# HGRN chunk scores with the queries stationary on four column strips

## The chip, the cores and the metric

One Trainium2 chip; the kernel runs on all eight of its cores, each owning 128 of the 1024 tokens. The metric is the device time of the slowest core in microseconds. The engines are TensorE (PE in the rows, its weight loads PEld), VectorE (DVE), ScalarE (ACT), GpSimd (POOL) and SyncE (SP, which issues the DMAs).

## What is computed

One decoder block: a combined projection feeds four token mixers (forgetting attention "FoX", Mamba-2, GLA, HGRN2), then an output projection, cross attention over 256 memory tokens, and a gated MLP. The change touches HGRN2, which is a gated linear attention:

```
q_dec = q * exp(g_cs);  k_inv = k * exp(-g_cs)          # g_cs: running sum of log decay
att   = where(causal, einsum('bnihd,bnjhd->bnhij', q_dec, k_inv), 0.0)
o     = einsum('bnhij,bnjhv->bnihv', att, v)
o     = o + einsum('bnihd,bnhdv->bnihv', q_dec, s_in)   # state that enters the chunk
o     = rms_norm(o, o_norm);  return o * silu(g)
```

## The kernel before

Every core computes keys and values of all tokens, then the state that enters its own 128 tokens, and from there works on its 128 tokens alone. The stretch that matters is `pe_mixers`, `dve_mixers` and `act_mixers`, in which the four mixers are finished one after the other. Each engine has its own instruction list, written out by hand; a list runs in order, and engines wait for each other on named counters.

TensorE's list in this stretch is a chain of small steps, and between them stand **kv units**. A kv unit is one sixteenth of the cross-attention's memory keys and values: 24 matmuls of 256 columns (L1772 to L1774; each 32-bit product is done as three products of rounded halves). The units don't depend on the mixers. The table `FILL` says how many stand ahead of each step, so they are what TensorE does while other engines work. GpSimd prepares a unit's weights with two long instructions (`w_hi` L1459, `w_lo` L1461), into one of two buffers; it starts unit u+2 when TensorE has finished unit u. I number the units 0, 1, 2, ...; in the rows unit 2 is the one at 231 us.

The steps around the change, in TensorE's order: `scores(0,0)`, `scores(0,1)` (FoX logits of two heads in batches of key tiles, L592), `h_att` (HGRN scores, L629), `scores(0,2)`, unit 2, `h_out` (HGRN output, L634 to L646), unit 3, `y_ms(0)` (sum of squares for HGRN's norm, L696), `max_turned(0)` (FoX column maxima turned by TensorE, L599), unit 4, `g_att` (GLA scores, L653), unit 5, `max_rows(0)` (row maxima broadcast, L605), `g_out` (GLA output, from L634 again), `scores(1,0)` (the next two FoX heads, L592).

`h_att` is 16 matmuls: for each of two feature tiles `f` and eight chunks `n` of 16 queries, a stationary 128x128 block of keys (`HKN`, features by keys) meets 32 moving columns (`HQX`, 16 queries of two heads, each head's features zeroed in the other's columns). The result stands with the keys on the partitions, as `h_out` wants it.

VectorE's list: `biased(0,0)` and `biased(0,1)` (L961, FoX logits out of PSUM, with a bias), the causal mask on the HGRN scores (L1031, four instructions that wait for `att`), `biased(0,2)` (L966), `key_max(0)` (L976 to L978, maxima over keys, three instructions that read and write SBUF alone), `finish(0)` (HGRN's norm and gate, L1016 and L1023), GLA's mask (L1041), `row_max(0)` (L982, after `max_turned`), `shifted(0)` (L988, after `max_rows`). `scores(0,2)` waits until `biased(0,0)` has emptied its PSUM banks; `max_turned(0)` waits for `key_max(0)`; `max_rows(0)` waits for `row_max(0)`.

SyncE's list loads weight tiles into a ring of six slots, each load waiting until the slot's old tile has been used.

Of the kernel before, what the change touches and what calls it, by code (L numbers as in the profile page):

```python
# [17 lines left out]
F32 = mybir.dt.float32  # L18
# [6 lines left out]
P = 128  # L25
D = 1024
T = 1024
# [25 lines left out]

FILL = {"keys": 1, "states": 1, "h_att": 0, "h_out": 1, "h_ms": 1, "g_att": 1, "g_out": 1, "g_ms": 1, "s_att": 1, "s_out": 1, "s_ms": 1,
        "fox_rows": 1, "fox_v": 1, "fox_ms": 1, "q_norm": 1, "probs": 2, "probs2": 0}
BATCHES = ((0, 3), (3, 6), (6, 8))

# [85 lines left out]

def build_program(nc):
    dram = lambda n, s: nc.dram_tensor(n, s, F32, kind="ExternalInput").ap()
    place_d = dram("place", (P, P))
    xT, xown, wall = dram("xT", (KT, P, T)), dram("xown", (P, KT, NX)), dram("wall", (R_END - KT, P, T))
    par_d, const_d, valid_d = (dram("par", (P, N_PAR)), dram("consts", (P, N_CONST)),  # L150
                                     dram("valid", (64, T)))
# [2 lines left out]
    with ExitStack() as ctx:  # L154
# [61 lines left out]
        take = over(X_AT)  # L216
        MTH, MTL = take("mem_hi", [P, KT, N_MEM], F32R), take("mem_lo", [P, KT, N_MEM], F32R)
        take("unused", [P, 2, T])
        KM, SX = take("mem_k", [P, KT, N_MEM]), take("probs", [P, 2, T])
        TMP, RM = take("tmp", [P, 4, NO]), take("mem_rstd", [P, N_MEM])  # L220
        TOK_AT = X_AT + 5 * 2 * TB + 4 * (4 * NO + N_MEM)
# [237 lines left out]
        def pe_mixers(pe, split_matmuls):  # L459
# [163 lines left out]
            def h_att():  # L623
                pe.wait_ge(E("att_ready"), 1)
                pe.wait_ge(E("h_kn"), 2 * NH)
                for f in range(2):
                    for n in range(NH):
                        at = 32 * (NH * f + n)
                        mm = pe.matmul(PS[2][:, at:at + 32], HKN[:, f, n, :], HQX[:, f, n, :, :], start=True, stop=True)  # L629
                mm.then_inc(E("att"), 1)  # L630

            def read_out(bank, at, s2, sb, q):
# [2 lines left out]
                pe.matmul(bank[:, at + 1:at + NO], sb, q[:, 1:NO], start=True, stop=False, skip_group_check=True)  # L635

            def h_out():
                pe.wait_ge(E("att_m"), 1)
                pe.wait_ge(E("h_qe"), 1)
                for f in range(2):  # L640
                    for hh in range(2):
                        r = slice(64 * hh, 64 * hh + 64)
                        read_out(PS[3][r, :], NO * f, HS2[r, f, :], HSB[r, f, :], ow(f"hq{f}")[r, :])
                    for hh in range(2):
                        r, at = slice(64 * hh, 64 * hh + 64), P * f + 64 * hh
                        mm = pe.matmul(PS[3][r, NO * f + 2:NO * f + NO], VT[:, 2, NPT, at:at + 64], HATT[:, 2 * f + hh, :],  # L646
                                       start=False, stop=True, skip_group_check=True)
                mm.then_inc(E("y_mm"), 1)
# [5 lines left out]
                mm.then_inc(E("att"), 1)  # L654

            def g_out():
                pe.wait_ge(E("att_m"), 2)
# [16 lines left out]
                mm.then_inc(E("att"), 1)  # L674

            def s_out():
                pe.wait_ge(E("att_m"), 3)
                pe.wait_ge(E("s_ce"), 1)
                for g in range(2):
                    for hh in range(2):  # L680
                        h, r, o = 2 * g + hh, slice(64 * g, 64 * g + 64), slice(64 * hh, 64 * hh + 64)
                        read_out(PS[3][o, :], NO * g, SS2[r, hh, :], SSB[r, hh, :], CE[r, h, :])
                    for hh in range(2):
                        h, o = 2 * g + hh, slice(64 * hh, 64 * hh + 64)
                        mm = pe.matmul(PS[3][o, NO * g + 2:NO * g + NO], XDT[:, 64 * h:64 * h + 64], DD[:, h, :],
                                       start=False, stop=True, skip_group_check=True)
# [12 lines left out]
            kv("states")  # L699
            scores(0, 0)  # L700
            scores(0, 1)
            kv("h_att")
            h_att()
            scores(0, 2)
            kv("h_out")
            h_out()
            kv("h_ms")
            y_ms(0)
            max_turned(0)
            kv("g_att")  # L710
            pe.wait_ge(E("y_ln"), 1)
            g_att()
# [152 lines left out]
        def dve_mixers(dve, link):  # L865
# [160 lines left out]
            biased(0, 1)  # L1026

            dve.wait_ge(E("att"), 1)
            for f in range(2):
                for hh in range(2):  # L1030
                    ins = dve.tensor_tensor(HATT[:, 2 * f + hh, :].rearrange("p (n c) -> p n c", c=CH_HGRN),  # L1031
                                            PS[2][:, 256 * f:256 * f + 256].rearrange("p (n h c) -> p n h c", h=2, c=CH_HGRN)[:, :, hh, :],
                                            MC.rearrange("p (n c) -> p n c", c=CH_HGRN), ALU.mult)
                    link(ins) if f + hh < 2 else ins.then_inc(E("att_m"), 1)
            biased(0, 2)
            key_max(0)
            finish(0)
            dve.wait_ge(E("att"), 2)
# [6 lines left out]
            biased(1, 0)  # L1045
            finish(1)
            biased(1, 1)
            dve.wait_ge(E("att"), 3)
# [338 lines left out]
        @block.sync  # L1387
        def _(sp):
            x_tiles = [ring_of_x(k) for k in range(KT)]

            def weight_tile(i):

                return (None, 1, 2, None, None, 0)[i] if i < 6 else i - KT

            def freed(i):

                if i in x_tiles:
                    sp.wait_ge(E("sm_mm"), x_tiles.index(i) + 1)
                    sp.wait_ge(E("x_lo"), x_tiles.index(i) + 2)
                    sp.wait_ge(E("x_sq"), x_tiles.index(i) + 1)  # L1400
                elif i < R_OWN:
                    sp.wait_ge(*w_split(weight_tile(i)))
                elif i < R_V:
                    sp.wait_ge(E("w_used"), i - R_OWN + 1)
                elif i < R_MEM:
                    sp.wait_ge(*w_split(W_V + i - R_V))
                elif i < R_KV:
                    sp.wait_ge(E("m_lo"), KT // 2 * (i - R_MEM + 1))
                    sp.wait_ge(E("m_sq"), i - R_MEM + 1)
                elif i < R_OUT:  # L1410
                    sp.wait_ge(*w_split(W_KV + i - R_KV))
                elif R_KV_LATE <= i < R_O:
                    sp.wait_ge(*w_split(W_KV + N_KV + i - R_O))
                elif i < R_DOWN:
                    sp.wait_ge(E("w_used"), NW + i - R_OUT + 1 - (KV_LATE if i >= R_O else 0))
                else:
                    sp.wait_ge(*down_split(i - R_DOWN))

            sp.dma_start(RING[:, 0, 0:512], xT[0][:, 0:512]).then_inc(E("first_x"), 16)
            sp.dma_start(RING[:, 1:3, 0:256], wall[1:3].rearrange("n p c -> p n c")[:, :, 0:256]).then_inc(E("first_w"), 16)  # L1420
            for i in (0, 5, 3, 1, 2, 4, *range(6, R_END)):
                s, _, before = place(i)
                if before is None:

                    sp.wait_ge(E("o_mm"), KT)
                elif before >= 0:
                    freed(before)
                src = xT[x_tiles.index(i)] if i in x_tiles else wall[weight_tile(i)]
                c0, c1 = {0: (512, T), 1: (256, T), 2: (256, T), 5: (0, 256)}.get(i, (0, T))
                sp.dma_start(slot(i)[:, c0:c1], src[:, c0:c1]).then_inc(loaded[s], 16)  # L1430
                if i == x_tiles[-1] + 1:
                    sp.dma_start(PLACE[:], place_d).then_inc(E("inputs"), 16)
                    sp.dma_start(PAR[:, KT:N_PAR], par_d[:, KT:N_PAR]).then_inc(E("inputs"), 16)
                    sp.dma_start(XR[:], xown).then_inc(E("inputs"), 16)
# [544 lines left out]
```

## Time and profile before

| | us |
|---|---|
| median of 3 runs (503.09 to 545.73) | 503.96 |
| the profiled execution | 503.09 |
| span of its slowest core (core 3; cores 481.8 to 501.3) | 501.3 |
| TensorE busy, share of that span | 96% |
| VectorE / ScalarE / GpSimd busy | 57% / 32% / 24% |

The profile is of one execution on its slowest core. Rows of a timeline begin with the start and the length in us; "x16" is a count of instructions, and the brackets hold idle time of the engine just ahead of the row and what ended it. "PEclk" is the granted TensorE clock as a share of 2.4 GHz. Matmuls overlap, so the length of a TensorE row is more than the time it holds the queue: the step from one row's start to the next row's start is what a step costs.

### The profile page before, as it was taken

How to read it: one execution, taken by the hardware profiler on the slowest of the kernel's cores; microseconds unless marked ns; L12 is line 12 of the kernel's file. 1: busy time of each engine (PE TensorE's matmuls, PEld its weight loads, DVE VectorE, ACT ScalarE, POOL GpSimd, SP SyncE). 2: the span in 40 equal slices, each digit the busy share in tenths (PEclk: the TensorE clock that was granted, in tenths of full speed). 3: DMA queues.
4: the chain of work that ended last, by engine and by line, in shares of the span. 5: the costliest groups of instructions: out<-in, count | busy, mean ns of one | idle time of the engine just before them, and what ended most of it. 6: DMA issues, size and time to landing. Idle time of an engine off the chain costs nothing.

```text
span 501.3 us, 8330 instructions; the slowest of 8 cores (481.8 to 501.3 us)
## 1 busy us (share of the span) xinstructions
PE 480.9 (96%) x3442; PEld 431.1 (86%) x3442; DVE 283.6 (57%) x532; ACT 161.4 (32%) x298; POOL 122.6 (24%) x90
## 2 busy tenths in 40 slices
PE   4999999999999999999998999998999999989996
PEld 2666788889899999988986899968999999989885
DVE  3783899982444005597466444562245555587773
ACT  5741534322054025460131333332131111102662
POOL 0045043300523222432866211610200000091000
PEclk9999999999999999997999999998888888877888
DMA  7795011108921121411323158831999888886931
GB/s 204 235 312 191 1 42 44 42 1 247 266 75 43 43 68 47 139 45 43 119 93 126 43 151 272 269 108 39 290 339 328 269 239 253 238 252 184 315 112 42
DMA packets 22165, 77.32 MB, mean 154 GB/s; under 512 B 2606, under 2 KB 3248, under 8 KB 22128
## 3 DMA queue, kind: packets, MB, share of 16 engines
q1 hardware_dynamic: 21952, 76.79, 49.6%
q8 instruction: 27, 0.44, 0.4%
q14 instruction: 10, 0.08, 0.0%
q10 hardware_dynamic: 144, 0.00, 0.0%
q0 software_dynamic: 32, 0.00, 0.0%
HBM read 76.26 MB, written 0.52 MB: 153 GB/s over the span
## 4 chain that ended last, share of the span: by engine, by line
PE 88%; DVE 6%; DMA 2%; issue 1%; ACT 1%; SPq 1%; DVEq 0%; ACTq 0%
PE psum L1172 17%; PE psum L1772 15%; PE psum L1774 15%; PE psum L1773 15%; PE psum L1083 8%; PE psum L1855 4%; DMA ring<-xT 2%; PE psum L618 1%; PE psum L1158 1%; PE psum L1140 1%; PE psum L1097 1%; PE psum L406 1%; PE psum L592 1%; DVE g_qx L950 1%; PE psum L1792 1%
## 5 line engine op out<-in xcount | busy, mean ns | idle before, releaser
L1459 POOL TENSOR_SCALAR w_hi<-ring 128x1024 fp32r<-128x1024 f32 x28 | 31.3, 1117 | 195.8 <-PE psum L1774 119.5
L1461 POOL TENSOR_TENSOR w_lo<-ring,w_hi 128x1024 fp32r<-128x1024 f32 x28 | 70.3, 2512 | 2.3
L1772 PE MATMUL psum<-x_hi,w_hi 128*128 128x512 f32 x128 | 52.7, 411 | 8.1 <-DVE w_lo L1603 7.4
L1172 PE MATMUL psum<-gained,more_ring 128*128 128x128 f32 (+1 forms) x384 | 53.7, 313 | 2.0 <-DVEq L1343 2.0
L1172 PEld LDWEIGHTS psum<-gained,more_ring 128*128 128x128 f32 x384 | 53.0, 228 | 2.2 <-DVEq L1343 2.2
L1772 PE MATMUL psum<-w_hi,x_hi 128*128 128x256 f32 x192 | 54.2, 282 | 0.0
L1773 PE MATMUL psum<-w_lo,x_hi 128*128 128x256 f32 x192 | 53.6, 279 | 0.0
L1774 PE MATMUL psum<-w_hi,x_lo 128*128 128x256 f32 x192 | 53.6, 279 | 0.0
L1774 PE MATMUL psum<-x_hi,w_lo 128*128 128x512 f32 x128 | 51.1, 399 | 0.0
L1773 PE MATMUL psum<-x_lo,w_hi 128*128 128x512 f32 x128 | 51.1, 399 | 0.0
L1172 PE MATMUL psum<-gained,ring 128*128 128x130 f32 (+1 forms) x320 | 43.4, 308 | 0.0
L1172 PEld LDWEIGHTS psum<-gained,ring 128*128 128x128 f32 x320 | 43.0, 223 | 0.0
L1772 PEld LDWEIGHTS psum<-x_hi,w_hi 128*128 128x128 f32 x128 | 24.4, 190 | 18.0 <-DVE w_lo L1603 7.4
L1772 PEld LDWEIGHTS psum<-w_hi,x_hi 128*128 128x128 f32 x192 | 36.1, 188 | 0.3 <-issue 0.2
L1773 PEld LDWEIGHTS psum<-w_lo,x_hi 128*128 128x128 f32 x192 | 36.1, 188 | 0.3 <-issue 0.2
L1774 PEld LDWEIGHTS psum<-w_hi,x_lo 128*128 128x128 f32 x192 | 36.1, 188 | 0.0
L1774 PEld LDWEIGHTS psum<-x_hi,w_lo 128*128 128x128 f32 x128 | 24.3, 190 | 5.9
L1773 PEld LDWEIGHTS psum<-x_lo,w_hi 128*128 128x128 f32 x128 | 24.4, 191 | 5.6 <-issue 0.2
L386 DVE SCALAR_TENSOR_TENSOR mem_lo<-ring,params,mem_hi 128x256 fp32r<-128x256 f32 x8 | 5.8, 797 | 30.6 <-ACT mem_hi L313 30.6
L1374 POOL TENSOR_SCALAR down_hi<-ring 128x1024 fp32r<-128x1024 f32 x4 | 4.3, 1074 | 75.6 <-DMA ring<-wall 75.6
L1261 ACT ACTIVATE conv<-gate,params 128x128 f32<-128x128 f32 x22 | 10.9, 494 | 36.4 <-DVE gate L1340 36.4
L1855 PE MATMUL psum<-x_gain,ring 128*128 128x130 f32 (+1 forms) x192 | 21.8, 275 | 0.0
(356 smaller groups left out, 960.5 us busy)
## 6 DMA issues: line engine op xcount, KB each, us to landing
ring<-wall SPq DMA_DIRECT2D x96, 512.0 KB, 5.5
more_ring<-wall SPq DMA_DIRECT2D x36, 512.0 KB, 6.2
ring<-xT SPq DMA_DIRECT2D x7, 512.0 KB, 6.7
ring<-wall SPq DMA_DIRECT2D x2, 384.0 KB, 8.6
const<-consts SPq DMA_DIRECT2D x1, 646.5 KB, 11.1
x_own<-xown SPq DMA_DIRECT2D x1, 532.0 KB, 9.3
ring<-xT SPq DMA_DIRECT2D x2, 256.0 KB, 4.5
out<-out_sb SPq DMA_DIRECT2D x2, 256.0 KB, 2.4
```

What stands on the lines that cost most here:

```text
L386: dve.scalar_tensor_tensor(MTL[:, k, :], quad(slot(R_MEM + j))[:, c, :], par(P_MEM, k), MTH[:, k, :].bitcast(F32), ALU.mult, ALU.subtract)\
L406: mm = pe.matmul(PS[4 + j], B64, KSQ[:, j // 2, 512 * (j % 2):512 * (j % 2) + 512], start=True, stop=True)
L592: mm = pe.matmul(score_bank(i, hh)[:, at:at + NO], K[r, p, P * t:P * t + P], ow(f"fq{p}")[r, :], start=True, stop=True)
L1083: mm = pe.matmul(tail_bank(n)[:, 0:NO], weights(ring + n)[:, k, :], rhs(k), start=i == 0, stop=i == KT - 1)
L1172: mm = pe.matmul(tail_bank(i)[:, 0:NO - c0], weights(R_UP + i)[:, k, :], HX[:, k, c0:NO], start=k == 0, stop=k == KT - 1)
L1261: act.activation(FY[:, f % 2, 0:OWN], FG[:, f % 2, 2:NO], ACT.Identity, scale=PAR[:, P_FW.start + 3 * f + 2:P_FW.start + 3 * f + 3], bias= ...
L1459: pool.tensor_scalar(hi, slot(ring), 1.0, 1.0, ALU.mult, ALU.mult).then_inc(E("w_rounded"), 1)
L1461: pool.tensor_tensor(lo, slot(ring), hi.bitcast(F32), ALU.subtract).then_inc(E("w_split"), 1)
L1772: pe.matmul(out, hi_w, hi_x, start=first, stop=False, **form)
L1773: pe.matmul(out, hi_w, lo_x, start=False, stop=False, **form)
L1774: return pe.matmul(out, lo_w, hi_x, start=False, stop=last, **form)
L1855: mm = pe.matmul(own_bank(m)[:, 0:n], weights(R_OWN + m)[:, k, :], XO[:, k, lead:NX], start=k == 0, stop=k == KT - 1)
```

## The change

`h_att` swaps its operands: the 32 query columns become stationary and the 128 keys move. Chunk n = 4b + s goes to partitions 32s to 32s+31 (column strip s of the array) at columns 128(2f + b) of the bank. Sixteen matmuls as before. The scores now stand with the queries on the partitions. VectorE masks them with one instruction over 512 columns into a new SBUF tile `ATQ`, with a mask `MQ` that SyncE loads from DRAM (128 KB) behind weight tile `R_KV + 8`. A new TensorE step `h_turned` transposes the four 128x128 blocks back into the same bank, and VectorE copies them into `HATT` with two instructions, in place of the four masking ones. `h_out` therefore waits for `att_m` 2, and the later counts rise by one.

In `FILL`, `h_att` goes from 0 to 1 and `g_out` from 1 to 0; the place of the `h_att` unit moves behind `scores(0,2)`, ahead of `h_turned`; and `max_turned(0)` moves from behind `y_ms(0)` to right behind `h_out`.

```diff
-FILL = {"keys": 1, "states": 1, "h_att": 0, "h_out": 1, "h_ms": 1, "g_att": 1, "g_out": 1, ...
+FILL = {"keys": 1, "states": 1, "h_att": 1, "h_out": 1, "h_ms": 1, "g_att": 1, "g_out": 0, ...
@@ h_att (TensorE)
-                        at = 32 * (NH * f + n)
-                        mm = pe.matmul(PS[2][:, at:at + 32], HKN[:, f, n, :], HQX[:, f, n, :, :], start=True, stop=True)
+                        b, s = divmod(n, 4)
+                        at = P * (2 * f + b)
+                        mm = pe.matmul(PS[2][32 * s:32 * s + 32, at:at + P], flat(HQX[:, f, n, :, :]), HKN[:, f, n, :], start=True, stop=True,
+                                       skip_group_check=True)
+                mm.then_inc(E("att"), 1)
+
+            def h_turned():
+                pe.wait_ge(E("att_m"), 1)
+                for i in range(4):
+                    mm = pe.transpose(PS[2][:, P * i:P * i + P], ATQ[:, i, :], IDN)
                 mm.then_inc(E("att"), 1)
@@ TensorE's list
             scores(0, 1)
-            kv("h_att")
             h_att()
             scores(0, 2)
+            kv("h_att")
+            h_turned()
             kv("h_out")
             h_out()
+            max_turned(0)
             kv("h_ms")
             y_ms(0)
-            max_turned(0)
             kv("g_att")
@@ VectorE's list
             dve.wait_ge(E("att"), 1)
+            dve.wait_ge(E("inputs"), 96)
+            dve.tensor_tensor(masked(ATQ[:]), masked(quad(PS[2])), MQ[:].unsqueeze(1).to_broadcast([P, 2, 2, P]), ALU.mult).then_inc(E("att_m"), 1)
+            biased(0, 2)
+            dve.wait_ge(E("att"), 2)
             for f in range(2):
-                for hh in range(2):
-                    ins = dve.tensor_tensor(HATT[:, 2 * f + hh, :]..., PS[2][...], MC..., ALU.mult)
-                    link(ins) if f + hh < 2 else ins.then_inc(E("att_m"), 1)
-            biased(0, 2)
+                ins = dve.tensor_copy(HATT[:, 2 * f:2 * f + 2, :].rearrange("p h (n c) -> p n h c", c=CH_HGRN),
+                                      PS[2][:, 256 * f:256 * f + 256].rearrange("p (n h c) -> p n h c", h=2, c=CH_HGRN))
+            ins.then_inc(E("att_m"), 1)
             key_max(0)
@@ SyncE's list
+                if i == R_KV + KT:
+                    sp.wait_ge(E("v_mm"), 3 * KT)
+                    sp.dma_start(flat(MQ[:]), mask_d).then_inc(E("inputs"), 16)
```

TensorE's list before, from the second batch of FoX scores to the GLA scores; each "L1772 ... [waits kv_out,w_split]" row opens a kv unit, of which the other 23 matmuls are left out:

```order
L629 MATMUL psum<-h_qx,h_keys 128x32 [waits h_kn,att_ready]
...
L592 MATMUL psum<-own,fox_k 128x130 [waits biased]
...
L1772 MATMUL psum<-mem_hi,w_hi 128x256 [waits kv_out,w_split]
...
L634 MATMUL psum<-own,h_s_77 64x1 [waits h_qe,att_m]
...
L696 MATMUL psum<-tmp,const 128x260 [waits y_sq]
L599 MATMUL psum<-const,key_max 65x128 [waits key_max]
...
L653 MATMUL psum<-g_qx,g_keys 128x256 [waits att_ready,y_ln]
```

The same piece of the changed kernel (its lines are numbered higher; L632 is `h_att`, L639 `h_turned`, L1789 opens a unit, L601 is `max_turned`, L706 `y_ms`, L663 `g_att`, L607 `max_rows`):

```order
L632 MATMUL psum<-h_keys,h_qx 32x128 [waits h_kn,att_ready]
...
L594 MATMUL psum<-own,fox_k 128x130 [waits biased]
...
L1789 MATMUL psum<-mem_hi,w_hi 128x256 [waits kv_out,w_split]
...
L639 MATMUL psum<-const,h_att_q 128x128 [waits att_m]
...
L644 MATMUL psum<-own,h_s_79 64x1 [waits h_qe,att_m]
...
L601 MATMUL psum<-const,key_max 65x128 [waits key_max]
...
L706 MATMUL psum<-tmp,const 128x260 [waits y_sq]
...
L663 MATMUL psum<-g_qx,g_keys 128x256 [waits att_ready,y_ln]
L663 MATMUL psum<-g_qx,g_keys 128x256
L607 MATMUL psum<-const,softmax 128x65 [waits mx]
```

A kv unit now stands between `scores(0,2)` and the transposes and another between these and `h_out`; `max_turned` comes a unit earlier in the chain of steps, and no unit is left between `g_att` and `max_rows`.

VectorE's list before, around the HGRN mask:

```order
L961 TENSOR_TENSOR probs_t<-psum,key_bias 128x390 [waits scored]
...
L1031 TENSOR_TENSOR h_att<-psum,const 128x128 [waits att]
L1031 TENSOR_TENSOR h_att<-psum,const 128x128 [waits dve_own] x3
L966 SCALAR_TENSOR_TENSOR probs_t<-psum,key_bias,const 128x130 [waits scored]
...
L976 TENSOR_TENSOR key_max<-probs_t 128x1040 [waits biased]
```

and in the changed kernel:

```order
L972 TENSOR_TENSOR probs_t<-psum,key_bias 128x390 [waits scored]
...
L1042 TENSOR_TENSOR h_att_q<-psum,h_mask_sb 128x512 [waits inputs,att]
L977 SCALAR_TENSOR_TENSOR probs_t<-psum,key_bias,const 128x130 [waits scored]
...
L1046 COPY h_att<-psum 128x8x2x16 [waits att]
L1046 COPY h_att<-psum 128x8x2x16
L987 TENSOR_TENSOR key_max<-probs_t 128x1040 [waits biased]
```

The three `key_max` instructions (before: L976 to L978) now stand behind two copies that wait for TensorE's transposes.

## Rows read from the trace of the kernel before

**Rows 1.** Chain that ended last: start us, length, engine, what, line.

```profile
228.76 0.95 DVE probs_t L961 x2
229.76 1.24 PE psum L592 x8
```

**Rows 2.** Timeline of TensorE, 222 to 253 us.

```profile
224.88 3.76 PE L629 MATMUL psum<-h_qx,h_keys 128*128 128x32 f32 x32
229.76 1.24 PE L592 MATMUL psum<-own,fox_k 64*128 64x130 f32 x8 [1.13 <-DVE probs_t L961]
...
236.04 0.29 PE L634 MATMUL psum<-own,h_s 64*64 64x1 f32 x4
...
237.76 0.38 PE L1772 MATMUL psum<-mem_hi,w_hi 128*128 128x256 f32 x1
...
240.70 0.60 PE L696 MATMUL psum<-tmp,const 128*128 128x260 f32 x2
241.13 0.60 PE L599 MATMUL psum<-const,key_max 128*65 128x128 f32 x4
...
244.41 1.03 PE L653 MATMUL psum<-g_qx,g_keys 128*128 128x256 f32 x4
...
248.11 1.00 PE L605 MATMUL psum<-const,softmax 65*128 65x65 f32 x8
248.95 0.33 PE L634 MATMUL psum<-own,g_s 128*128 128x1 f32 x2
...
250.93 0.94 PE L592 MATMUL psum<-own,fox_k 64*128 64x130 f32 x12
```

**Rows 3.** Windows: length, busy us of PE, PEld, DVE, ACT, POOL, PEclk, DMA.

```profile
231.00:236.00 5.00, 5.00 (x24) 4.90 (x24) 4.17 (x10) 0.00 (x0) 0.00 (x0) 0.54 0.01 3
...
270.00:275.00 5.00, 4.29 (x24) 3.63 (x24) 1.45 (x4) 1.32 (x3) 2.55 (x2) 1.00 0.42 147
...
342.00:344.00 2.00, 2.00 (x11) 2.00 (x11) 0.86 (x3) 0.00 (x0) 0.00 (x0) 0.50 0.00 0
```

**Rows 4.** Timeline of TensorE at 215 us: 32-column strips of another step.

```profile
215.08 0.99 PE L542 MATMUL psum<-values,key_tok 128*32 128x64 f32 x56
```

**Rows 5.** Timeline of VectorE, 228 to 250 us.

```profile
228.68 1.97 DVE L961 TENSOR_TENSOR probs_t<-psum,key_bias 128x390 f32<-128x390 f32 x4
...
232.90 1.24 DVE L976 TENSOR_TENSOR key_max<-probs_t 128x1040 f32<-128x1040 f32 x1
...
234.91 0.43 DVE L978 TENSOR_TENSOR key_max<-key_max 128x260 f32<-128x260 f32 x1
...
245.47 0.88 DVE L1041 TENSOR_TENSOR g_att<-psum,const 128x256 f32<-128x256 f32 x2 [0.64 <-PE psum L653]
246.27 0.68 DVE L982 TENSOR_REDUCE softmax<-psum 65x4 f32<-65x512 f32 x1
```

**Rows 6.** Timeline of GpSimd (POOL) and VectorE: preparing units, and the second `key_max`.

```profile
212.64 2.37 POOL L1461 TENSOR_TENSOR w_lo<-ring,w_hi 128x1024 fp32r<-128x1024 f32 x1
...
236.27 1.04 POOL L1459 TENSOR_SCALAR w_hi<-ring 128x1024 fp32r<-128x1024 f32 x1 [9.16 <-PE psum L1774]
237.40 2.39 POOL L1461 TENSOR_TENSOR w_lo<-ring,w_hi 128x1024 fp32r<-128x1024 f32 x1
...
262.36 1.84 DVE L976 TENSOR_TENSOR key_max<-probs_t 128x1040 f32<-128x1040 f32 x1
...
265.18 2.71 POOL L1461 TENSOR_TENSOR w_lo<-ring,w_hi 128x1024 fp32r<-128x1024 f32 x1
265.68 2.51 DVE L978 TENSOR_TENSOR key_max<-key_max 128x260 f32<-128x260 f32 x1
```

**Rows 7.** DMA issues: tiles, queue, count, KB each, median us to landing.

```profile
ring<-wall SPq DMA_DIRECT2D x96, 512.0 KB, 5.5
```

**Rows 8.** Timeline of TensorE: two later idle gaps, in brackets.

```profile
270.71 0.71 PE L696 MATMUL psum<-tmp,ones 128*128 128x260 f32 x2 [2.05 <-ACT tmp L818]
...
341.03 4.16 PE L1158 MATMUL psum<-xa_probs_t,mem_v 128*128 128x130 f32 x20 [1.61 <-ACT xa_probs_t L1247]
```

More of the change, by code:

```diff
@@ L52 @@
 TAU = 16.0
-FILL = {"keys": 1, "states": 1, "h_att": 0, "h_out": 1, "h_ms": 1, "g_att": 1, "g_out": 1, "g_ms": 1, "s_att": 1, "s_out": 1, "s_ms": 1,
+FILL = {"keys": 1, "states": 1, "h_att": 1, "h_out": 1, "h_ms": 1, "g_att": 1, "g_out": 0, "g_ms": 1, "s_att": 1, "s_out": 1, "s_ms": 1,
         "fox_rows": 1, "fox_v": 1, "fox_ms": 1, "q_norm": 1, "probs": 2, "probs2": 0}
@@ L147, in build_program @@
     dram = lambda n, s: nc.dram_tensor(n, s, F32, kind="ExternalInput").ap()
-    place_d = dram("place", (P, P))
+    place_d, mask_d = dram("place", (P, P)), dram("h_mask", (P, 2 * P))
     xT, xown, wall = dram("xT", (KT, P, T)), dram("xown", (P, KT, NX)), dram("wall", (R_END - KT, P, T))
@@ L218, in build_program @@
         take("unused", [P, 2, T])
+        ATQ = nc.alloc_sbuf_tensor_at("h_att_q", [P, 4, P], F32, offset=X_AT + 2 * 2 * TB)
+        MQ = nc.alloc_sbuf_tensor_at("h_mask_sb", [P, 2, P], F32, offset=X_AT + 2 * 2 * TB + 2 * TB // 4 * 2)
         KM, SX = take("mem_k", [P, KT, N_MEM]), take("probs", [P, 2, T])
@@ L637, in h_out @@
             def h_out():
-                pe.wait_ge(E("att_m"), 1)
+                pe.wait_ge(E("att_m"), 2)
                 pe.wait_ge(E("h_qe"), 1)
@@ L656, in g_out @@
             def g_out():
-                pe.wait_ge(E("att_m"), 2)
+                pe.wait_ge(E("att_m"), 3)
                 for p in range(2):
@@ L676, in s_out @@
             def s_out():
-                pe.wait_ge(E("att_m"), 3)
+                pe.wait_ge(E("att_m"), 4)
                 pe.wait_ge(E("s_ce"), 1)
@@ L1028, in dve_mixers @@
             dve.wait_ge(E("att"), 1)
-            for f in range(2):
-                for hh in range(2):
-                    ins = dve.tensor_tensor(HATT[:, 2 * f + hh, :].rearrange("p (n c) -> p n c", c=CH_HGRN),
-                                            PS[2][:, 256 * f:256 * f + 256].rearrange("p (n h c) -> p n h c", h=2, c=CH_HGRN)[:, :, hh, :],
-                                            MC.rearrange("p (n c) -> p n c", c=CH_HGRN), ALU.mult)
-                    link(ins) if f + hh < 2 else ins.then_inc(E("att_m"), 1)
-            biased(0, 2)
+            dve.wait_ge(E("inputs"), 96)
+            masked = lambda ap: ap.rearrange("p (f b) k -> p f b k", f=2)
+            dve.tensor_tensor(masked(ATQ[:]), masked(quad(PS[2])), MQ[:].unsqueeze(1).to_broadcast([P, 2, 2, P]), ALU.mult).then_inc(E("att_m"), 1)
+            biased(0, 2)
+            dve.wait_ge(E("att"), 2)
+            for f in range(2):
+                ins = dve.tensor_copy(HATT[:, 2 * f:2 * f + 2, :].rearrange("p h (n c) -> p n h c", c=CH_HGRN),
+                                      PS[2][:, 256 * f:256 * f + 256].rearrange("p (n h c) -> p n h c", h=2, c=CH_HGRN))
+            ins.then_inc(E("att_m"), 1)
             key_max(0)
             finish(0)
-            dve.wait_ge(E("att"), 2)
+            dve.wait_ge(E("att"), 3)
             for n in range(NG):
@@ L1047, in dve_mixers @@
             biased(1, 1)
-            dve.wait_ge(E("att"), 3)
+            dve.wait_ge(E("att"), 4)
             dve.wait_ge(E("dd_exp"), 1)
@@ L1939, in _places, with _h_mask @@
     return p
+def _h_mask():
+    row, b, key = np.arange(P)[:, None, None], np.arange(2)[None, :, None], np.arange(P)[None, None, :]
+    query = CH_HGRN * (4 * b + row // 32) + row % CH_HGRN
+    return (key <= query).astype(np.float32).reshape(P, 2 * P)
 def _consts(c):
@@ L1973 @@
         maps.append({"xT": np.ascontiguousarray(rows.T.reshape(KT, P, T)), "xown": _features(own), "wall": wall, "par": par,
-                     "place": _places(), "consts": _consts(c), "valid": np.ascontiguousarray(np.broadcast_to((tokens >= 0).astype(np.float32), (64, T)))})
+                     "place": _places(), "h_mask": _h_mask(), "consts": _consts(c), "valid": np.ascontiguousarray(np.broadcast_to((tokens >= 0).astype(np.float32), (64, T)))})
     nc = _bacc.Bacc("TRN2", target_bir_lowering=False, num_devices=CORES)
```

## The prediction

> **What bounds the kernel now.** I read the chain of work that ended last first, because a saving counts only where it lies on that chain. At the place of the change it runs through VectorE: two `biased(0,0)` instructions end at 229.71, and only then does TensorE start the third batch of FoX scores, at 229.76 [rows 1]. TensorE's timeline says the same from its side: `h_att` runs from 224.88, and the batch behind it begins after 1.13 us of idle time that VectorE ended [rows 2]. Up to 229.76 VectorE is late, not TensorE. From there on TensorE has no gap until it starts the next heads' scores at 250.93, and every step in between is a term below: the third batch and unit 2 to 236.04, `h_out` 1.72, unit 3 2.94, `y_ms` 0.43, `max_turned` with unit 4 3.28, `g_att` with unit 5 3.70, `max_rows` 0.84, `g_out` 1.98; the seven from 236.04 sum to 14.89 [rows 2]. As `max_turned` with a unit takes 3.28 and a unit 2.94, `max_turned` alone holds the queue for 0.34.
>
> Two more things to see. The clock: from 231 to 236 the granted share is 0.54, that is mostly the lower level of 1.2 GHz, so unit 2 takes, from the end of the batch at 231.00 to 236.04, 5.0 us, where unit 3 takes 2.94 [rows 1, 2, 3]. And GpSimd: `key_max` costs VectorE 2.44 us the first time (232.90 to 235.34), when GpSimd is idle [rows 5, 6], and 5.83 us the second time (262.36 to 268.19), when GpSimd prepares weights [rows 6]. Both engines pay: the `w_lo` there takes 2.71 instead of 2.39. An instruction of `key_max` evidently waits while GpSimd is inside one of its own, and gets its turn between two.
>
> **The change part by part.**
>
> *The strips.* L629 takes 3.76 us for 32 recorded matmuls (two for each in the code). The nearest row for strips is L542: 56 matmuls on four 32-column strips with 64 moving columns in 0.99 us [rows 4], 14 groups of four, 0.07 us a group. With 128 columns I take twice that, 0.14, times 8 groups: 1.1 us, an estimate from that row; the upper bound is today's 3.76, if the strips don't run side by side. So `h_att` ends between 226.0 and 228.6. Both lie before 229.76, the operands `biased(0,0)` waits for are the older batches, and VectorE's instructions up to there are unchanged. The saving of up to 2.7 us becomes idle time: **0**. The cover is VectorE's own lateness; without it the change would be worth up to 2.7 us.
>
> The Trainium skill recommends this very swap for 32 moving columns (TensorEngine Tiling, Performance Considerations) and puts its worth at up to four times. The trace's strips agree with the factor (the sentence on L542 above); if all of it reached the end it would give what the first rival below says.
>
> *The mask load.* SyncE issues it behind weight tile `R_KV + 8`, whose slot is free when unit 2's `w_lo` ends, at 215.01 [rows 6]. A tile of 512 KB lands 5.5 us after issue [rows 7]; the mask, a quarter of that, behind it in the queue would be there by 226 even if it took as long again. VectorE wants it when `biased(0,1)` is done, at 230.65 [rows 5]. **0**; were it later, unit 2, which ends at 236.04, covers it. The next weight tile is asked for only when unit 3's weights are split, so it waits for nothing new.
>
> *VectorE's mask.* One instruction of 512 columns in place of four, done while TensorE is in unit 2: **0**.
>
> *Unit 2, then the transposes.* Unit 2 keeps its place behind the third batch, so it ends at 236.04 as before, with the same low clock: the idle time that precedes the low spell grows from 1.13 to nearly 4 us, which is no reason for it to go away. At 236.04 `h_turned` now runs: four transposes, priced by the four of L599: 0.34 in the queue, 0.60 until the last has landed [rows 2]. **+0.34** on TensorE.
>
> *VectorE behind it.* It has waited since `biased(0,2)`, from about 232.5. From 236.64 it copies twice 256 columns out of PSUM; no such copy is in the trace, and the neighbours are L1041 (two of 256 columns with a mask, 0.88) and L982 (512 columns read once, 0.68) [rows 5]; I take 0.80. `key_max` starts at 237.44 instead of 232.90. Queued behind it are `finish(0)`, GLA's mask and `row_max(0)`.
>
> *`max_turned`, which waits for it.* TensorE does unit 3 (2.94) and `h_out` (1.72) after the transposes and arrives at 236.04 + 0.34 + 4.66 = 241.04. When is `key_max` done? If it ran alone, at 239.88, hidden. But GpSimd starts on unit 4's weights when unit 2 ends: `w_hi` at 236.27, `w_lo` from 237.40 to 239.79 [rows 6], and then at once on unit 5's, since unit 3 has ended by 239.4. Before, the first `key_max` had GpSimd's 9.16 us of idle time for itself. Now it meets the same traffic as the second one, so I take that row's 5.83: done at 243.27, and TensorE waits **2.23**. The upper bound has each of its three instructions behind a whole one of GpSimd's, so that the two engines' work adds up: `w_lo` until 239.79, a `w_hi` of 1.04, another `w_lo` of 2.39, and `key_max`'s own 2.44 in between make 245.66, a wait of 4.6. The lower bound is 0.
>
> *Unit 5's new place.* From `max_turned` on the new order takes 3.28 (with unit 4), 0.43 (`y_ms`), 2.94 (unit 5), 1.03 (`g_att` until it lands). Then nothing stands between `g_att` and `max_rows`, and TensorE waits for GLA's mask and `row_max`, 245.47 to 246.95 = 1.48 [rows 5], with two hand-overs of 0.03; then 0.84 and 1.98: 12.04 in all. Before, unit 5 covered that wait.
>
> *Sum.* The next heads' scores start at 236.04 + 5.00 + 2.23 + 12.04 = 255.31 instead of 250.93: **+4.4**. Its parts are +0.34 (transposes), +1.81 (unit 5 no longer covers VectorE), +2.23 (`key_max` behind GpSimd). With the bounds: +2.15 to +6.8. Behind this point all steps, GpSimd's too, follow TensorE in the old order, and I find no slack there that would absorb the shift. Against the profiled execution: 503.09 (span 501.3 and 1.8 around it) + 4.4 = 507.5. The median is 0.9 above that execution, so I forecast 503.96 + 4.4 = **508.3**.
>
> Beside this the Trainium skill says of the port pair that VectorE and GpSimd share (SBUF — State Buffer, Terms) that it is held for the full instruction and the loser blocks fully. The two `key_max` rows agree that it blocks. By the rule alone, with `w_lo` starting 0.04 us ahead of `key_max`, it would be the upper bound, +6.8.
>
> **The rivals.**
>
> *The saving of the strips arrives.* If the third batch were not held by `biased(0,0)` and the waits I add were hidden: 503.96 - 2.7 = 501.3, not slower. Against it stands the 1.13 us of idle time that `biased(0,0)` ended. It decides only if VectorE reaches 229.71 some 2.7 us sooner. Chance 0.04. If instead the strips don't overlap at all, the change does not do what it says, and the forecast stays as it is.
>
> *The low spell goes away.* With `h_att` dense instead of 32 columns at a time, the clock might stay up through unit 2: its 5.0 become 2.94, and the third batch gains some, about -2.5: 505.8. Against it: TensorE idles longer ahead of it. Chance 0.06.
>
> *`key_max` is hidden.* GpSimd late or VectorE served first: +2.15, 506.1. Against it the second `key_max`. Chance 0.18.
>
> *A new low spell.* The two new gaps (2.2 and 1.5 us) are of the size of those later in the trace: after 2.05 us the clock stayed at 1.00, after 1.61 us it was 0.50 [rows 3, 8]. A unit at the lower level costs some 2.1 more: 510.4, with the upper bound of `key_max` 512.9. Chance 0.25.
>
> *Slower by over 2%.* All three `key_max` instructions behind GpSimd (+6.8), and a low spell over a unit behind each of the two gaps (2.1 each): 515.0; it decides from a shift of 10.1 us. Chance 0.05.
>
> The forecast itself (508.3, and up to 510.8 with the upper bound of `key_max`) has 0.42.
>
> **How the numbers follow.** The range runs from 505.0 (the lost low spell and the hidden `key_max`, with some 0.8 below for the runs' own spread) to 512.9; it leaves out the first and the last rival and a little, some 0.15. About 2%, 10 us, is what a measurement of this kernel tells from no change. No case reaches 10 us faster: 0.01; slower by more: 0.06; within: 0.93.
>
> **What would show it.** Right: `h_att` near 1.1 us and an idle gap of nearly 4 us before the third batch, which still starts where `biased(0,0)` ends; `key_max` over 5 us long with GpSimd's `w_lo` beside it; TensorE idle ahead of `max_turned` on VectorE, and again ahead of `max_rows`; the next heads' scores 2 to 6 us later against unit 2's start. Wrong: the third batch earlier than before; a `key_max` of 2.4 us; unit 2 at full clock; TensorE without a gap from unit 2 to `g_out`.

## The result, and the profile after

The changed kernel takes 509.47 us, the median of 5 runs (508.85 to 510.06), beside 503.96 us before. The ratio is 1.0118, with a 95% interval of 1.0102 to 1.0134: slower, by 5.5 us between the medians, which is a clear difference but less than 2%. The forecast was 508.3, within 505.0 to 512.9. In the profiled execution before, cores 0 to 3 had a lower mean clock (0.93 to 0.94) than cores 4 to 7 (0.97 to 0.99), and in the one after all eight had 0.93 to 0.94, so a difference between the two spans is not the change's alone.

| | before | after |
|---|---|---|
| median, us | 503.96 | 509.47 |
| the profiled execution | 503.09 | 509.38 |
| span of its slowest core (core 3 in both) | 501.3 | 507.6 |
| TensorE busy, share of that span | 96% | 95% |
| idle ahead of the third batch / `max_turned` / `max_rows` | 1.13 / 0 / 0 | 3.80 / 1.41 / 1.57 |

The timeline of TensorE on core 3, after (start, length, engine, line; in brackets idle time ahead of the row and what ended it). These rows answer to [rows 2].

```profile
225.76 1.08 PE L632 MATMUL psum<-h_keys,h_qx 128*32 128x128 f32 x32
230.64 0.72 PE L594 MATMUL psum<-own,fox_k 64*128 64x130 f32 x8 [3.80 <-DVE probs_t L972]
...
235.75 0.60 PE L639 MATMUL psum<-const,h_att_q 128*128 128x128 f32 x4
239.12 0.28 PE L644 MATMUL psum<-own,h_s 64*64 64x1 f32 x4
...
242.31 0.65 PE L601 MATMUL psum<-const,key_max 128*65 128x128 f32 x4 [1.41 <-DVE key_max L989]
245.63 0.60 PE L706 MATMUL psum<-tmp,const 128*128 128x260 f32 x2
248.90 1.03 PE L663 MATMUL psum<-g_qx,g_keys 128*128 128x256 f32 x4
251.50 1.45 PE L607 MATMUL psum<-const,softmax 65*128 65x65 f32 x8 [1.57 <-DVE softmax L993]
...
256.25 1.67 PE L594 MATMUL psum<-own,fox_k 64*128 64x130 f32 x12
...
261.80 0.94 PE L594 MATMUL psum<-own,fox_k 64*128 64x130 f32 x12
```

The strips take 1.08 us instead of 3.76, and TensorE then stands still until the same VectorE instruction as before releases the third batch: 4.88 us from `h_att`'s start in both kernels. The two bracketed waits behind it are new. They are the same on all eight cores (1.40 to 1.41 and 1.57 us).

The timelines of VectorE and of GpSimd beside them, after; they answer to [rows 5, 6]:

```profile
236.39 0.76 DVE L1046 COPY h_att<-psum 128x256 f32<-128x256 f32 x2 [3.22 <-PE psum L639]
237.06 1.23 DVE L987 TENSOR_TENSOR key_max<-probs_t 128x1040 f32<-128x1040 f32 x1
238.33 2.75 DVE L988 TENSOR_TENSOR key_max<-key_max 128x520 f32<-128x520 f32 x1
241.12 1.14 DVE L989 TENSOR_TENSOR key_max<-key_max 128x260 f32<-128x260 f32 x1
...
250.77 0.68 DVE L993 TENSOR_REDUCE softmax<-psum 65x4 f32<-65x512 f32 x1
```

```profile
237.21 3.31 POOL L1478 TENSOR_TENSOR w_lo<-ring,w_hi 128x1024 fp32r<-128x1024 f32 x1
240.49 1.49 POOL L1476 TENSOR_SCALAR w_hi<-ring 128x1024 fp32r<-128x1024 f32 x1
```

`key_max` takes 5.20 us (237.06 to 242.26) instead of 2.44. Its first instruction is ahead of `w_lo` by 0.15 us and undisturbed (1.23), and `w_lo` takes 3.31 instead of 2.39; then the second ends half a microsecond after `w_lo`, and the third 0.3 us after `w_hi`, which takes 1.49 instead of 1.04.

Windows of core 3 and, below, of core 0, after (length, busy us of PE, PEld, DVE, ACT, POOL, PEclk, DMA share, GB/s):

```profile
231.00:236.00 5.00, 5.00 (x35) 4.88 (x32) 2.17 (x7) 0.05 (x1) 0.00 (x0) 0.66 0.01 3
252.00:258.00 6.00, 6.00 (x35) 4.66 (x34) 2.42 (x3) 2.41 (x3) 1.08 (x1) 0.51 0.31 100
```

```profile
252.00:258.00 6.00, 6.00 (x56) 5.29 (x56) 3.42 (x4) 2.42 (x3) 1.10 (x1) 1.00 0.31 99
```

Behind the 1.57 us gap core 3 goes to the lower clock, 1.2 GHz (PEclk 0.51), and `max_rows` with `g_out` takes 4.75 us (251.50 to 256.25) instead of 2.82. Cores 4 and 7 do so too, and core 1 a little later; core 0 and the other three keep the full clock behind the same gap.

### The profile page after: what moved, and what is told of

It is laid out like the page before. It is cut to its first block, busy times and chain, and to the rows that moved or that the text cites. A ratio compares the mean times of both kernels' runs of the same rounds, so it can differ in the third digit from the quotient of the medians.

```text
span 507.6 us, 8339 instructions; the slowest of 8 cores (500.3 to 507.6 us)
## 1 busy us (share of the span) xinstructions
PE 482.7 (95%) x3446; PEld 431.1 (85%) x3446; DVE 285.2 (56%) x531; ACT 161.1 (32%) x298; POOL 123.2 (24%) x90
## 4 chain that ended last, share of the span: by engine, by line
PE 88%; DVE 8%; issue 1%; DMA 1%; ACT 1%; SPq 0%; DVEq 0%; ACTq 0%
PE psum L1185 17%; PE psum L1789 16%; PE psum L1791 15%; PE psum L1790 15%; PE psum L1096 8%; PE psum L1872 4%; PE psum L620 1%; DMA ring<-xT 1%; PE psum L1171 1%; PE psum L1153 1%; PE psum L1809 1%; DVE key_max L988 1%; PE psum L1110 1%; PE psum L408 1%; PE psum L594 1%
## 5 line engine op out<-in xcount | busy, mean ns | idle before, releaser
L1789 PE MATMUL psum<-x_hi,w_hi 128*128 128x512 f32 x128 | 53.2, 416 | 7.3 <-DVE w_lo L1620 6.2
L1789 PE MATMUL psum<-w_hi,x_hi 128*128 128x256 f32 x192 | 54.2, 282 | 0.0
L1789 PEld LDWEIGHTS psum<-x_hi,w_hi 128*128 128x128 f32 x128 | 24.5, 191 | 17.6 <-DVE w_lo L1620 6.2
L1789 PEld LDWEIGHTS psum<-w_hi,x_hi 128*128 128x128 f32 x192 | 36.1, 188 | 0.3 <-issue 0.2
```

The source lines that it names most:

```text
L1789: pe.matmul(out, hi_w, hi_x, start=first, stop=False, **form)
```

## The experiments

They ran on other chips, where the kernel before takes 486.4 to 486.7 us, so I compare ratios, each against the kernel before on the same chip. "Stage" is the time from `h_att`'s first row to that of `scores(1,1)`, from the timelines of TensorE of one execution, mean over the eight cores and highest.

| run | ratio to before, 95% interval | stage, mean (highest), us |
|---|---|---|
| r_before | 0.9992, 0.9974 to 1.0011 | 29.47 (30.64) |
| r_after | 1.0122, 1.0102 to 1.0143 | 34.26 (37.03) |
| e1_order_only | 1.0091, 1.0061 to 1.0120 | 34.02 (34.13) |
| e2_strips_old_order | 1.0046, 1.0026 to 1.0066 | 30.95 (31.79) |
| e3_unit_ahead | 1.0032, 1.0009 to 1.0055 | 30.70 (32.62) |
| e4_unit_ahead_refill | 0.9979, 0.9955 to 1.0003 | 26.78 (27.95) |
| e5_hold_gpsimd | 1.0099, 1.0075 to 1.0124 | 34.39 (35.18) |
| e6_unit5_back | 1.0058, 1.0040 to 1.0076 | 31.43 (32.72) |
| e8_gla_late | 1.0074, 1.0043 to 1.0104 | 31.17 (33.39) |
| e9_strips_gla_late | 0.9907, 0.9887 to 0.9926 | 24.71 (24.72) |
| e10_change_gla_late | 1.0043, 1.0026 to 1.0059 | 31.03 (32.93) |
| e11_gla_mid | 0.9975, 0.9956 to 0.9994 | 27.54 (29.67) |

My theory: the strips' saving only lengthens the idle time ahead of the third batch, and the loss comes from the new order, which meets GpSimd and uncovers VectorE. Rival: the strips' own train (mask, transposes, copies) is what costs. Second rival: it is the chip's clock, granted at 0.93 on average on the slowest cores of the first two profiles and at 0.98 on the other chips.

**The two kernels again.** Neither is edited.

> The kernel before, unchanged, for its trace on the chip of the experiments and as a measure of what two equal kernels differ by. Every theory: a ratio of 1.000 within 0.3%; TensorE idle ahead of the third batch of scores (about 1.1 us) and not again until the next heads' scores; first key_max about 2.4 us.

> The change, unchanged, beside the same base as the experiments. Theory (the new order and its waits cost the time, whatever the chip): 1.009 to 1.013, waits of 1.4 us ahead of max_turned and 1.57 us ahead of max_rows, key_max about 5.2 us. Rival (a third or more of the 1.2% was a clock granted more sparingly on the first chip): 1.004 to 1.008 with the same waits.

The changed kernel is slower by the same ratio, 1.0122, with the same two waits, at a mean clock of 0.98. The second rival is out.

**The order alone** keeps the old scores and mask:

```diff
-FILL = {... "h_att": 0, ... "g_out": 1, ...}
+FILL = {... "h_att": 1, ... "g_out": 0, ...}
             scores(0, 1)
-            kv("h_att")
             h_att()
             scores(0, 2)
+            kv("h_att")
             kv("h_out")
             h_out()
+            max_turned(0)
             kv("h_ms")
             y_ms(0)
-            max_turned(0)
```

> The kernel before with the new order alone (its own HGRN scores and mask, no transposes; unit 2 behind the third batch, max_turned right behind h_out, no unit between g_att and max_rows). Theory A (the order costs: unit 5 no longer covers VectorE between g_att and max_rows, and key_max meets GpSimd): here key_max still starts right behind the third batch while GpSimd is idle, so it takes 2.4 us and max_turned does not wait; what is left is the uncovered wait of 1.5 to 1.8 us ahead of max_rows, 505.8 us, and up to 507.7 if the clock falls behind that gap. Theory B (the turned layout itself costs: transposes, two more PSUM reads, strips): same as before, 504.

**The strips alone**, with the old `FILL` and the transposes right behind the third batch (the mask, the copies and the load are the change's):

```diff
-            h_att()     # 32 columns moving
+            h_att()     # strips
             scores(0, 2)
+            h_turned()
             kv("h_out")
             h_out()
```

> The strips, the loaded mask, the transposes and the copies, but the old order and the old table: the transposes stand right behind the third batch, unit 2 between them and h_out, unit 5 between g_att and max_rows. Theory A: TensorE waits some 0.3 us for the mask and spends 0.34 on the transposes, the copies and key_max run under unit 2 while GpSimd is idle, so key_max takes 2.4 us and nothing waits for it: 504.6 us. Theory B: the detour costs what it did, 508 to 509. The 3.8 us of idle time ahead of the third batch should be there in either.

The order alone costs 0.91%, three quarters of the change's loss. On the scale of 503.96 that is 4.6 us, where I gave it at most 3.7. TensorE's timeline of e1_order_only, core 0, shows the wait ahead of `max_rows` and, a microsecond and a half later, about half the clock (the scores take 1.67 us instead of 0.94):

```profile
249.15 1.10 PE L605 MATMUL psum<-const,softmax 65*128 65x65 f32 x8 [1.57 <-DVE softmax L982]
...
253.09 1.67 PE L592 MATMUL psum<-own,fox_k 64*128 64x130 f32 x12
```

Ahead of `max_turned` TensorE does not wait there: without transposes `key_max` runs while GpSimd rests, 2.44 us. The stage is 4.5 us longer than before's; 1.57 are the wait, and the rest goes with the lower clock, which comes on all eight cores here but on three in r_after, so the costs of order and strips don't simply add up. The strips alone save nothing either. They lose 0.46% (2.3 us, where I gave them 0.65), so the rival has a part in the loss. In the trace the transposes directly behind the third batch wait for the mask, 0.30 to 0.82 us, here on TensorE of e2_strips_old_order, core 5:

```profile
230.59 0.72 PE L594 MATMUL psum<-own,fox_k 64*128 64x130 f32 x8 [3.80 <-DVE probs_t L972]
232.13 1.12 PE L639 MATMUL psum<-const,h_att_q 128*128 128x128 f32 x4 [0.82 <-DVE h_att_q L1042]
```

**Unit 5 put back** into the change:

```diff
-FILL = {... "h_ms": 1, "g_att": 1, "g_out": 0, ...}
+FILL = {... "h_ms": 0, "g_att": 1, "g_out": 1, ...}
```

> The change, but with the table at h_ms 0 and g_out 1, so that unit 5 stands between the GLA scores and max_rows again, and unit 4 behind y_ms(0). Theory: the 1.57 us ahead of max_rows goes, and on the cores that had it the low clock behind it; 1.6 to 3.5 us below the change, that is 1.003 to 1.008 of before; the 1.4 us ahead of max_turned stays. Rival (strips, transposes and copies are what costs): within 0.5 us of the change.

This one number of the table gives back 0.64% of the 1.22: the stage is 2.8 us shorter than the change's, 1.57 of it the wait and the rest low clock, of which no core shows any behind `max_rows` now. The rival said at most 0.5 us, so at least this half of the loss is not the strips' own train. The wait ahead of `max_turned` stays, 1.40 us. TensorE of e6_unit5_back, core 0:

```profile
242.72 0.65 PE L601 MATMUL psum<-const,key_max 128*65 128x128 f32 x4 [1.40 <-DVE key_max L989]
...
250.19 1.00 PE L607 MATMUL psum<-const,softmax 65*128 65x65 f32 x8
```

**GpSimd held back** in the change until `key_max(0)` is done:

```diff
             for u in range(2, N_KV):
+                if u == 4:
+                    pool.wait_ge(E("key_max"), 1)
                 split(W_KV + u, ring_of_kv(u), u % 2)
```

> The change, but GpSimd waits for key_max(0) before it prepares unit 4's weights. Theory (key_max is slow because GpSimd works at the same time): key_max 2.4 to 2.5 us instead of 5.2, no wait ahead of max_turned; unit 4's weights are then ready only at about 239.5 + 3.45 = 243.0 on the time scale of the change's trace, and TensorE, through max_turned at about 241.3, waits for them about 1.7 us, so the total is 0 to +1 us from the change's. Rival (key_max is slow by its place behind the copies out of PSUM): still about 5 us, the wait ahead of max_turned stays and the one for the weights comes on top, +3 us.

VectorE's and TensorE's timelines of e5_hold_gpsimd, core 0:

```profile
235.96 1.23 DVE L989 TENSOR_TENSOR key_max<-probs_t 128x1040 f32<-128x1040 f32 x1
237.22 0.70 DVE L990 TENSOR_TENSOR key_max<-key_max 128x520 f32<-128x520 f32 x1
237.96 0.43 DVE L991 TENSOR_TENSOR key_max<-key_max 128x260 f32<-128x260 f32 x1
```

```profile
242.01 0.39 PE L1791 MATMUL psum<-mem_hi,w_hi 128*128 128x256 f32 x1 [1.61 <-POOL w_lo L1480]
```

`key_max` is back at 2.4 us in the same place, behind the same copies, so its 5.20 us is GpSimd's doing. The stage gains nothing (34.39 against 34.26), as the wait moves to the weights of unit 4: 1.61 us, with 1.7 expected. The interval of its ratio overlaps the change's.

**A unit into the gap**, ahead of the third batch, first alone and then with unit 5 back as well:

```diff
             h_att()
+            kv("h_att")
             scores(0, 2)
-            kv("h_att")
             h_turned()
# e4 also
-FILL = {... "h_ms": 1, "g_att": 1, "g_out": 0, ...}
+FILL = {... "h_ms": 0, "g_att": 1, "g_out": 1, ...}
```

> The changed kernel with one line moved: unit 2 ahead of the third batch of FoX scores, in the gap of 3.8 us that the strips left. If the strips' saving is real and only went into that gap (theory A), unit 2 runs there at full clock in 2.9 us, the batch still starts where biased(0,0) ends, and everything behind comes 2.9 us earlier, and some 2 more for the low clock that unit 2 no longer meets: 503 to 505 us, no slower than the kernel before; GpSimd starts on unit 4 three us before key_max, so key_max takes under 4 us. If the gap is no place for work (theory B: VectorE or the weights' preparation is late there too), 509.

> As the run with unit 2 moved ahead, and in the table the unit ahead of y_ms(0) goes back between g_att and max_rows (h_ms 0, g_out 1). Theory A: the wait ahead of max_rows (1.57 us after the change) is covered again, so some 1.8 us faster than that run, 501 to 503 us, and faster than the kernel before. Theory B: no difference between the two.

The unit fills 3.0 of the 3.8 us, and the transposes come early enough for `key_max` to take 2.43 us and to be done about when GpSimd starts again. Alone this ends at 1.0032, a little worse than I gave it, because `max_rows` still waits 1.57 us, with low clock behind. With unit 5 back too, the stage is 2.7 us shorter than before's, and the time 0.21% less, within what was expected, but the interval holds 1. TensorE of e4_unit_ahead_refill still has two gaps, here on core 6; behind them cores 1 and 6 have a low clock (0.67 and 0.71 from 232 to 237), the other six the full one:

```profile
229.94 0.72 PE L594 MATMUL psum<-own,fox_k 64*128 64x130 f32 x8 [0.81 <-DVE probs_t L972]
231.48 1.12 PE L639 MATMUL psum<-const,h_att_q 128*128 128x128 f32 x4 [0.82 <-DVE h_att_q L1042]
```

**What makes VectorE late.** The chain of the changed kernel, followed further up than I did before the prediction, names it (start, length, what):

```profile
225.73 2.55 DVE g_qx L961
...
229.56 1.04 DVE probs_t L972 x2
230.64 0.72 PE psum L594 x8
```

VectorE stands at GLA's queries and keys: L946 to L952 of the kernel before, 5.2 us from 223.55 to 228.76, of which one instruction beside GpSimd's `w_lo` (224.76 to 227.11) takes 2.5. VectorE of the kernel before, core 3:

```profile
223.55 0.23 DVE L946 TENSOR_SCALAR own<-own 128x130 f32<-128x130 f32 x1
...
224.85 2.54 DVE L950 TENSOR_TENSOR g_qx<-g_att,const 128x256 f32<-128x256 f32 x1
...
228.47 0.29 DVE L952 TENSOR_TENSOR own<-own,g_g 128x128 f32<-128x128 f32 x1
```

The GLA scores need them only at 244.41 [rows 2]. So I moved this block, first behind `key_max(0)`, in the kernel before (e8) and in the change (e10):

```diff
-            dve.wait_ge(E("g_exp"), 2 * NG + 1)
-            gq = ow("gq")
...
             biased(0, 0)
...
             key_max(0)
+            dve.wait_ge(E("g_exp"), 2 * NG + 1)
+            gq = ow("gq")
...
             finish(0)
```

> The kernel before, but VectorE prepares GLA's queries and keys (about 5 us, which stood ahead of biased(0,0)) only behind key_max(0); TensorE's list is untouched. Theory (VectorE's lateness ahead of the third batch of scores is this preparation): the 1.13 us of idle time goes and with it, if it is what brings it, the low clock over unit 2 (about 2 us): 1 to 3.2 us below before, 0.993 to 0.998. Rival (the preparation only moves the wait, to the GLA scores or finish(0)): within 0.5 us of before.

> The change, with nothing else than GLA's preparation moved behind key_max(0). Theory: the 3.8 us gap ahead of the third batch goes (the strips' 2.7 and the old 1.1) and the low clock behind it, so 4 to 6 us below the change, 1.000 to 1.004 of before, while the 1.4 us ahead of max_turned and the 1.57 us ahead of max_rows stay; above e8_gla_late by the order's waits less the strips' 2.7, that is 1 to 3 us. Rival (the order's waits grow by what the gap loses): no more than 2 us below the change.

In both the gap ahead of the third batch is gone (it starts 3.75 and 1.01 us after `h_att` instead of 4.88). But e8_gla_late is slower than before, 0.74%: the wait only moved, as the rival said, and the loss is 3.6 us where the rival allowed 0.5. The block now meets GpSimd, and on five of the eight cores the GLA scores wait 3.92 us for it. VectorE, GpSimd and TensorE of its core 7:

```profile
236.08 2.42 DVE L1029 TENSOR_SCALAR own<-own 128x130 f32<-128x130 f32 x1
...
240.37 2.65 DVE L1033 TENSOR_TENSOR g_qx<-g_att,const 128x256 f32<-128x256 f32 x1
...
244.14 2.40 DVE L1035 TENSOR_TENSOR own<-own,g_g 128x128 f32<-128x128 f32 x1
```

```profile
235.97 2.45 POOL L1460 TENSOR_TENSOR w_lo<-ring,w_hi 128x1024 fp32r<-128x1024 f32 x1
...
240.35 2.39 POOL L1460 TENSOR_TENSOR w_lo<-ring,w_hi 128x1024 fp32r<-128x1024 f32 x1
...
244.05 2.34 POOL L1460 TENSOR_TENSOR w_lo<-ring,w_hi 128x1024 fp32r<-128x1024 f32 x1
```

```profile
246.68 2.04 PE L653 MATMUL psum<-g_qx,g_keys 128*128 128x256 f32 x4 [3.92 <-DVE own L1035]
```

Instructions that take 0.2 to 0.4 us alone take 2.4 to 2.7. In the change the move gives back 0.8%, 3.8 us, just short of the 4 to 6 expected: on five cores GLA's scores wait about 0.7 us there too, and the order's two waits remain. e8_gla_late therefore doesn't serve as a counterpart for the strips.

**All together**: the change with unit 5 back, `key_max(0)` ahead of the copies and GLA's block behind them. Then (second diff), as its counterpart without strips, the kernel before with GLA's block where GpSimd rests, behind `biased(0,1)` and ahead of the HGRN mask. The diffs leave out where the block is taken away, which is as above.

```diff
-FILL = {... "h_ms": 1, "g_att": 1, "g_out": 0, ...}
+FILL = {... "h_ms": 0, "g_att": 1, "g_out": 1, ...}
             biased(0, 2)
+            key_max(0)
             dve.wait_ge(E("att"), 2)
...
             ins.then_inc(E("att_m"), 1)
-            key_max(0)
+            dve.wait_ge(E("g_exp"), 2 * NG + 1)
+            gq = ow("gq")
...
             finish(0)
```

```diff
             biased(0, 1)
+            dve.wait_ge(E("g_exp"), 2 * NG + 1)
+            gq = ow("gq")
...
             dve.wait_ge(E("att"), 1)
```

> The strips, the mask, the transposes and the new places of the change, with GLA's preparation behind the copies as in e8_gla_late, key_max(0) ahead of the copies and unit 5 back ahead of max_rows. Theory (the strips save 2.7 us and the transposes cost 0.34, and both arrive as soon as VectorE is not late): 2 to 2.7 us below e8_gla_late, 0.987 to 0.993 of before, TensorE without an idle gap from the strips to the next heads' scores. Rival (the strips' saving turns into another wait): equal to e8_gla_late within 0.5 us, with the idle time in a row of TensorE further on.

> The kernel before, without the strips and with TensorE's list untouched, but with GLA's preparation on VectorE behind biased(0,1), ahead of the HGRN mask, where GpSimd rests once unit 3 is split (in e8_gla_late, behind key_max(0), it met GpSimd and made the GLA scores wait 3.9 us). Theory (what e9_strips_gla_late gains, 0.93%, is both VectorE's lateness removed, about 1.1 us and the low clock, and the strips' own 2.7 less 0.34): TensorE without a gap from h_att on, 2 to 3.3 us below before, 0.993 to 0.996, and the rest, 1 to 2.5 us, is the strips'. Rival (the strips give nothing, it is all VectorE's order): equal to e9_strips_gla_late, 0.991. Another (the preparation only moves the wait): 0.999 or more, with idle time ahead of unit 2's successor h_out or of max_turned.

TensorE of e9_strips_gla_late, core 0, then of e11_gla_mid, core 3:

```profile
224.56 1.08 PE L632 MATMUL psum<-h_keys,h_qx 128*32 128x128 f32 x32
225.57 0.72 PE L594 MATMUL psum<-own,fox_k 64*128 64x130 f32 x8
229.16 0.60 PE L639 MATMUL psum<-const,h_att_q 128*128 128x128 f32 x4
229.52 0.36 PE L1788 MATMUL psum<-mem_hi,w_hi 128*128 128x256 f32 x1
...
234.25 0.65 PE L601 MATMUL psum<-const,key_max 128*65 128x128 f32 x4
...
242.10 1.00 PE L607 MATMUL psum<-const,softmax 65*128 65x65 f32 x8
...
249.26 0.94 PE L594 MATMUL psum<-own,fox_k 64*128 64x130 f32 x12
```

```profile
224.87 3.76 PE L629 MATMUL psum<-h_qx,h_keys 128*128 128x32 f32 x32
228.56 0.72 PE L592 MATMUL psum<-own,fox_k 64*128 64x130 f32 x8
...
251.46 0.94 PE L592 MATMUL psum<-own,fox_k 64*128 64x130 f32 x12
```

No row of TensorE in the stage has idle time ahead of it in either. e9_strips_gla_late beats both kernels, 0.9907; e11_gla_mid reaches 0.9975, short of the 0.993 to 0.996 expected, and the intervals are apart. Core against core at full clock the stage takes 24.70 with the strips (224.56 to 249.26) and 26.59 without (224.87 to 251.46). The 1.9 us between them is the strips' 2.68 less 0.36 for the transposes (229.16 to 229.52) and some 0.4 in the later steps, whose order differs. The means differ by 2.8 us; the remaining 0.9 comes from four cores of e11_gla_mid at the lower clock. Windows of e11_gla_mid, cores 1 and 3, and of e9_strips_gla_late, core 0, whose seven other cores read 1.00 as well:

```profile
228.00:234.00 6.00, 6.00 (x32) 5.71 (x32) 5.52 (x15) 0.00 (x0) 0.00 (x0) 0.50 0.25 90
...
228.00:234.00 6.00, 6.00 (x63) 5.01 (x62) 5.73 (x14) 0.39 (x1) 1.44 (x2) 1.00 0.27 90
```

```profile
225.00:245.00 20.00, 20.00 (x192) 17.81 (x184) 17.70 (x27) 3.40 (x8) 14.61 (x9) 1.00 0.31 107
```

With the old `h_att` four cores of eight (0, 1, 5 and 6) go to the lower clock behind it, core 1 already during it, although TensorE is never idle from its start on; with the strips none does. The other pair without a gap there agrees: ahead of 236 us e8_gla_late has the lower clock on three cores (0, 1 and 5), and e10_change_gla_late on none before its first wait. That the strips alone decide this is not shown, as the orders differ in both pairs.

## Why the prediction was near

**The strips: right.** 1.08 us (1.1 said), and an idle gap of 3.80 ahead of a third batch that starts as long after `h_att` as before: worth 0. That they are worth something once VectorE is not late e9_strips_gla_late shows, about 1.9 us and a steadier clock. What I had not asked is why VectorE was late. I took its instructions up to there as given, and five microseconds of them could stand elsewhere. The Trainium skill (TensorEngine Tiling (Array Packing), Overview) gives up to four times for a side of 32; 3.76 to 1.08 is 3.5 times.

**The mask, its load and the transposes: right.** No wait for any of the three in this order; the transposes hold the queue for 0.36 in e9_strips_gla_late (0.34 said). e2_strips_old_order shows what hides the mask: without unit 2 in front, the transposes wait 0.30 to 0.82 us for it.

**`key_max` behind GpSimd: the mechanism right, the size off.** Said were 5.83 us and a wait of 2.23; measured 5.20 and 1.41. I took the duration of the second `key_max` [rows 6] whole, but here its first instruction came ahead of `w_lo`. The Trainium skill (SBUF — State Buffer, Terms) says that the port pair is held for a full instruction and that the loser blocks; the rows agree, 0.70 to 2.75 on VectorE and 2.39 to 3.31 on GpSimd. The upper bound of 4.6 had GpSimd first at every turn, which the start times here do not bear out.

**Unit 5's new place: right in the wait, and one effect too few.** `max_turned` to `max_rows` takes 9.19 (9.22 said), the wait in it 1.57. The low clock behind this gap was a rival, at 0.25. It came, on four cores of eight (on three in r_after).

**Unit 2's low clock: wrong in size on this core.** I had it end 6.28 us after the third batch's start, as before; it ended after 5.11.

On core 3, then, the next heads' scores start 30.49 us after `h_att` (225.76 to 256.25) where it was 26.05 [rows 2]: +4.44, and +4.38 was said. That agreement is partly luck: -1.17 (unit 2), -0.82 (`key_max`) and +1.93 (low clock in `max_rows` and `g_out`) cancel to -0.06. Core by core this stretch grew by 2.7 to 5.7 us, 4.4 in the mean. The low clock went on beyond the point at which my sum ended, and `scores(1,1)` follows 5.55 us later (256.25 to 261.80) where `y_ms` and a unit at full clock take 4.35 on core 0 (254.43 to 258.78). The median, too, came 1.2 above the forecast, but that the two are the same is not shown: the profiled execution came 1.9 above the 507.5 that I had for it, and on core 3 `h_att` itself starts 0.88 later than before, which my sum does not touch. The term that was mis-sized most is the low clock behind the new gaps, 3.1 us on core 3, which I put outside the likeliest case.

**Open.** In most runs the total is worse than the mean stage says (r_after: 5.9 us more than before against 4.8; e8_gla_late: 3.6 against 1.7). The slowest core sets the time, and its stage is longer than the mean, but that this is all was not shown. Nor was e9's order tried without the strips, so that the 1.9 us for them is a difference between kernels whose orders differ as well.

## What to carry to other kernels

When a faster step ends in front of a wait, follow the waited-for engine back past the instruction that ends the wait: what stands there may be work that nobody needs yet, and moving it decides whether the saving arrives. Put a VectorE instruction that reads and writes SBUF alone into GpSimd's pauses; beside GpSimd's long instructions it took up to some ten times as long here (2.42 us instead of 0.23). A fill unit taken from in front of a wait cost the wait here, 1.57 us, and on some cores more than that again in clock.

## What the runs showed of the hardware

The contention cuts both ways: GpSimd's `w_lo` takes 3.31 instead of 2.39 and `w_hi` 1.49 instead of 1.04 where VectorE has the first turn (after, core 3). The same 1.57 us gap, in one execution, sends some cores to the lower clock and leaves others at the full one (0.51 on core 3, 1.00 on core 0). And here the lower clock also came without an idle gap: in e11_gla_mid core 1 went to it during the matmuls with 32 moving columns (4.56 us there, 3.7 on the others) and cores 0, 5 and 6 behind them, with TensorE busy for all of the 6 us shown.
